# Plans and gathers two items ahead, and a new order on TensorE, in the expert part of a chunked-attention, gMLP and MoE block

**Profile.** One profiled execution on the slowest core, in us unless ns is written; L12 is line 12 of the kernel. 1 busy time (PEld: TensorE's weight loads), 2 busy tenths in 40 slices (PEclk: granted clock), 3 DMA queues, 4 the chain that ended last, 5 costly groups with the idle time before them and its releaser, 6 DMA issues.

```text
span 1607.4 us, 24267 instructions
## 1 busy us (share of the span) xinstructions
PE 1404.7 (87%) x7992; PEld 703.1 (44%) x7993; DVE 484.4 (30%) x1346; ACT 237.7 (15%) x399; POOL 133.6 (8%) x142
## 2 busy tenths in 40 slices
PE   6999999997889899898999889979878886999965
PEld 5997666686233233333433323323322232443421
DVE  6734443343323222122222322232131122112221
ACT  3422564222010000000000000000000000000000
POOL 2000001000110111000011000100100100001010
PEclk9999999998899999999999999999998998999987
DMA  9330022264579998979788999999999999988770
GB/s 295 106 106 27 14 92 83 79 263 186 201 292 411 410 413 338 395 276 393 275 324 331 409 415 416 404 415 416 410 410 415 416 409 416 415 334 320 260 280 16
DMA packets 95754, 477.49 MB, mean 297 GB/s; under 512 B 8680, under 2 KB 33160, under 8 KB 45016
## 3 DMA queue, kind: packets, MB, share of 16 engines
q1 hardware_dynamic: 83168, 446.72, 69.4%
q0 software_dynamic: 11664, 29.51, 6.9%
q10 hardware_dynamic: 872, 0.57, 0.1%
HBM read 461.68 MB, written 15.09 MB: 297 GB/s over the span
## 4 chain that ended last, share of the span: by engine, by line
PE 55%; DMA 36%; DVE 4%; issue 3%; ACT 0%; DVEq 0%; SPq 0%; POOLq 0%; POOL 0%; ACTq 0%
DMA ring<-in_w_gate_up_dram 24%; PE PJ L1492 19%; PE SBK L1492 11%; DMA ring<-in_w_down_dram 9%; PE PJ L1280 9%; PE PJ L1323 7%; PE PJ L1332 3%; DMA work<-h_rows,plan_i 3%; PE TT L1530 2%; PE TT L1386 1%; PE SBK L1363 1%; PE TT L1373 1%; PE SBK L1476 1%; DVE work L1147 1%; DVE work L1149 0%
## 5 line engine op out<-in xcount | busy, mean ns | idle before, releaser
L1492 PE MATMUL PJ<-ring,work 128*64 128x512 f32 (+2 forms) x3264 | 640.0, 547 | 65.7 <-DMA ring<-in_w_gate_up_dram 56.2
L1492 PEld LDWEIGHTS PJ<-ring,work 128*64 128x64 f32 (+2 forms) x3264 | 213.7, 136 | 439.5 <-issue 361.9
L1492 PE MATMUL SBK<-ring,work 128*64 128x512 f32 (+2 forms) x1632 | 305.0, 531 | 4.7 <-DVE work L1156 4.6
L1492 PEld LDWEIGHTS SBK<-ring,work 128*64 128x64 f32 (+2 forms) x1632 | 108.6, 135 | 204.9 <-issue 184.7
L1118 DVE COPY work<-PJ 128x256 f32<-128x256 f32 (+1 forms) x66 | 29.4, 488 | 416.3 <-PE PJ L1492 416.3
L509 POOL DMA_INDIRECT out_dram<-work,plan_i x42 | 66.6, 1585 | 1007.7 <-issue 653.8
L724 ACT ACTIVATE work<-PJ 128x256 f32<-128x256 f32 (+1 forms) x66 | 25.4, 436 | 539.4 <-PE PJ L1492 539.4
L1045 DVE TENSOR_REDUCE plan_w<-SBK 128x2 f32<-128x6 f32 x34 | 5.6, 164 | 308.5 <-PE SBK L1465 308.5
L742 ACT ACTIVATE work<-SBK,plan_w 128x512 f32<-128x512 f32 (+2 forms) x42 | 27.7, 680 | 384.6 <-PE SBK L1492 384.6
L1530 PE MATMUL TT<-ident,work 128*128 128x128 f32 x332 | 57.3, 321 | 30.8 <-DVE work L1149 26.4
L1280 PE MATMUL PJ<-w_hi,hT_hi 128*128 128x256 f32 x256 | 73.5, 287 | 0.0
(11 more groups left out here) (226 smaller groups left out, 1245.3 us busy)
## 6 DMA issues: line engine op xcount, KB each, us to landing
ring<-in_w_gate_up_dram SPq DMA_DIRECT2D x264, 1024.0 KB, 7.3
ring<-in_w_down_dram SPq DMA_DIRECT2D x132, 1024.0 KB, 7.3
raw<-in_w_in_dram SPq DMA_DIRECT2D x18, 1024.0 KB, 10.0
raw<-in_w_out_dram SPq DMA_DIRECT2D x4, 1024.0 KB, 7.0
work<-in_x_dram SPq DMA_DIRECT2D x4, 512.0 KB, 5.2
raw<-in_w_branch_b_dram SPq DMA_DIRECT2D x2, 1024.0 KB, 5.2
work<-rel_rows POOLq DMA_DIRECT2D x8, 256.0 KB, 3.7
raw<-in_w_branch_a_dram SPq DMA_DIRECT2D x2, 1024.0 KB, 5.6
```

The costliest lines, as they stand in the source:

```text
L1492: ins = mm(dst[j * b:(j + 1) * b, off + col:off + col + n], lhs[:, off + c * P + j_in * b:off + c * P + (j_in + 1) * b], w[:, j * W + col: ...
```

**Old kernel.**

| what | value |
|---|---|
| time, median of 3 (lowest to highest) | 1608.14 us (1602.11 to 1608.66) |
| the profiled execution's own time | 1609.12 us |
| span of the profile | 1607.4 us |
| granted TensorE clock, mean | 0.94 |
| TensorE busy | 1404.7 us (87%) |
| VectorE busy | 484.4 us (30%) |
| ScalarE busy | 237.7 us (15%) |
| moved by DMA | 477.49 MB, mean 297 GB/s |

**Reference program.**

```python
def moe(h, router_w, router_b, w_gate_up, b_gate_up, w_down, b_down):
    logits = (h @ router_w + router_b).astype(jnp.float32)
    top_v, top_i = lax.top_k(logits, TOP_K)          # 4 of 32 experts for each of 512 tokens
    probs = jax.nn.softmax(top_v, axis=-1)
    ...
    def expert_block(args):                          # xb: the rows of one block, e: its expert
        xb, e = args
        gu = xb @ w_gate_up[e] + b_gate_up[e]        # 1024 -> 2048
        return clamped_swiglu(gu) @ w_down[e] + b_down[e]   # 1024 -> 1024
    ...
    y_assign = y_slots[dest] * w_sorted[:, None]
    return jnp.zeros((T, D), h.dtype).at[tok_sorted].add(y_assign)

def reference(...):
    ...
    x = x + merged @ w_out[l]                        # attention, spatial gating, merge
    h2 = rms_norm(x, norm2_g[l]).reshape(B * S, D)
    x = x + moe(h2, ...)
```

**Modification.** The plan and the gather of an item are made two items ahead instead of one, with a third pair of plan columns, and the plan's sums have a PSUM place of their own. TensorE's order in item i becomes: one or two middle gate-up chunks, the plan of i+2, the late chunks, the turning in of i+1, round 0 of the transposes, chunk 0 of i+1, round 1, the early chunks of i+1 (chunk 1, or 1 and 2), the down part of i. A form for at most 32 rows is added, with four column groups in place of two. The additional items get the same order of turning in.

```diff
-    SIZES = {64: [(64, 0)], 96: [(64, 0), (32, 512)], 128: [(128, 0)]}
-
-    ROUNDS = {64: [(0, 0, 256), (0, 256, 256)], 96: [(0, 0, 512), (1, 0, 256)], 128: [(0, 0, 512), (0, 512, 512)]}
+    SIZES = {32: [(32, 0)], 64: [(64, 0)], 96: [(64, 0), (32, 512)], 128: [(128, 0)]}
+
+    ROUNDS = {32: [(0, 0, 256)], 64: [(0, 0, 256), (0, 256, 256)], 96: [(0, 0, 512), (1, 0, 256)], 128: [(0, 0, 512), (0, 512, 512)]}
...
             with eng.If(count < 65):
-                body(64)
+                with eng.If(count < 33):
+                    body(32)
+                with eng.Else():
+                    body(64)
+                eng.nop()
...
+        def per_round(size):
+
+            return 2 // len(ROUNDS[size])
+
+        def through_round(item, size, n_):
+            return item * 2 + per_round(size) * (n_ + 1)
...
-                if j in (0, KD - 1, SLOTS - 1):
-                    sp.wait_ge({0: first_used, KD - 1: gu_ready, SLOTS - 1: yd_ready}[j], i + 1)
+                if j < KD:
+                    sp.wait_ge(up_used, i * KD + (j + 1))
                 else:
-                    sp.wait_ge(chunk_used, i * (SLOTS - 3) + (j if j < KD else j - 1))
+                    sp.wait_ge(down_used, i * (SLOTS - KD) + (j - KD + 1))
...
+            gather(load(pool, N_AT + 2, S), 2)
             scatter(load(pool, N_AT, S), 0, first=True)
-            with pool.Fori(1, E - 1) as i:
-                n, nn = load(pool, i + N_AT, S), load(pool, i + (N_AT + 1), S)
-                gather(nn, i + 1)
+            with pool.Fori(1, E - 2) as i:
+                n, ahead = load(pool, i + N_AT, S), load(pool, i + (N_AT + 2), S)
+                gather(ahead, i + 2)
                 scatter(n, i)
...
+            def start_item(i, base):
                 dve.wait_ge(plan_taken, i)
-                dve.wait_ge(plan_ready, i + 1)
+                dve.wait_ge(plan_ready, i + 2)
                 shift_plan(base, 0)
-                dve.wait_ge(gathered, i * 32 + 32)
+                dve.wait_ge(gathered, i * 32 + 2 * 32)
                 settle(dve)
-                by_rows(dve, nn, lambda size: plan(i + 1, size, i + 1, base, 2))
+
+            with dve.Fori(1, E - 2) as i:
+                base = i * STEP + B1
+                n, nn, ahead = (load(dve, i + (N_AT + k), S) for k in range(3))
+                start_item(i, base)
+                by_rows(dve, ahead, lambda size: plan(i + 2, size, i + 2, base, 4))
                 by_rows(dve, n, lift(i))
                 by_rows(dve, nn, turned_in(i + 1))
-                by_rows(dve, n, finish(i, i, base, 3))
+                by_rows(dve, n, finish(i, i, base, 5))
                 take_plan(i)
...
+            EARLY = {32: 3, 64: 3, 96: 2, 128: 2}
+            MIDDLE = {32: 4, 64: 4, 96: 4, 128: 3}
+
+            def up_early(item):
+                return lambda size: up(item, list(range(1, EARLY[size])))(size)
+
+            def up_middle(item):
+                return lambda size: up(item, list(range(EARLY[size], MIDDLE[size])))(size)
+
+            def up_late(item):
+                return lambda size: up(item, list(range(MIDDLE[size], KD)))(size)
...
-            def turn(item):
+            def turn(item, rounds=(0, 1)):
 
                 def go(size):
-                    for n_, (blk, c0, w) in enumerate(ROUNDS[size]):
-                        o = SIZES[size][blk][1] + c0
-                        pe.wait_ge(gs_ready, item * 2 + (n_ + 1))
-                        pe.wait_ge(us_ready, item * 2 + (n_ + 1))
-                        if n_ and size != 64:
+                    pe.wait_ge(plan_ready, item + 3)
+                    for n_ in rounds[:len(ROUNDS[size])] if rounds[0] < len(ROUNDS[size]) else ():
+                        blk, c0, w = ROUNDS[size][n_]
+                        pe.wait_ge(gs_ready, through_round(item, size, n_))
+                        pe.wait_ge(us_ready, through_round(item, size, n_))
+                        if n_ and size > 64:
                             pe.wait_ge(turned_read, item * 2 + n_)
                         for at, src in zip(turned_at(size, n_), (gs, us)):
                             for c in range(0, w, P):
-                                pair = o + c // (2 * P) * 2 * P
+                                col = c0 + c
+                                pair = SIZES[size][blk][1] + col // (2 * P) * 2 * P
                                 last = nc.tensor.transpose(TT[:, at + c:at + c + P],
-                                                           every_other(src[:, pair:pair + 2 * P], c // P % 2), ident[:])
-                        last.then_inc(turned, 1)
+                                                           every_other(src[:, pair:pair + 2 * P], col // P % 2), ident[:])
+                        last.then_inc(turned, per_round(size))
...
+                    pe.wait_ge(xT_ready, item + 2)
...
             def item(i, n, nn):
 
-                by_rows(pe, n, up(i, [1]))
+                by_rows(pe, n, up_middle(i))
+                plan(i + 2)
+                by_rows(pe, n, up_late(i))
                 pe.wait_ge(y_ready, i)
-                plan(i + 1)
-                by_rows(pe, n, up(i, [2, 3, 4, 5, 6, 7]))
                 by_rows(pe, nn, turn_in(i + 1))
-                by_rows(pe, n, turn(i))
+                by_rows(pe, n, turn(i, [0]))
+
+                pe.wait_ge(gs_ready, i * 2 + 2)
+                pe.wait_ge(us_ready, i * 2 + 2)
                 by_rows(pe, nn, up(i + 1, [0]))
+                by_rows(pe, n, turn(i, [1]))
+                by_rows(pe, nn, up_early(i + 1))
                 by_rows(pe, n, down(i))
...
             n = load(pe, N_AT + E - 1, S)
-            by_rows(pe, n, up(E - 1, [1]))
+            by_rows(pe, n, up_middle(E - 1))
+            plan(E + 1)
+            by_rows(pe, n, up_late(E - 1))
             pe.wait_ge(y_ready, E - 1)
-            plan(E)
-            by_rows(pe, n, lambda size: [step(size) for step in (
-                up(E - 1, [2, 3, 4, 5, 6, 7]), turn(E - 1), down(E - 1))])
+            by_rows(pe, rows_left(pe, 0), turn_in(E))
+            by_rows(pe, n, lambda size: [step(size) for step in (turn(E - 1), down(E - 1))])
             n_extra = load(pe, NX_AT, EXTRA)
             with pe.Fori(0, EXTRA) as b:
                 with pe.If(b < n_extra):
                     n = rows_left(pe, b)
+                    by_rows(pe, n, up(b + E, list(range(6))))
+                    plan(b + (E + 2))
                     pe.wait_ge(y_ready, b + E)
                     settle(pe)
-                    by_rows(pe, n, turn_in(b + E))
-                    pe.wait_ge(xT_ready, b + (E + 1))
-                    plan(b + (E + 1))
+                    by_rows(pe, rows_left(pe, b + 1), turn_in(b + (E + 1)))
                     by_rows(pe, n, lambda size: [step(size) for step in (
-                        up(b + E, list(range(KD))), turn(b + E), down(b + E))])
+                        up(b + E, [6, 7]), turn(b + E), down(b + E))])
```

More of the change, by code:

```diff
@@ L287, in block_kernel @@
         gathered, xg_turned, xT_ready = sem("gathered"), sem("xg_turned"), sem("xT_ready")
[L288 to L291, removed]
+        up_used, down_used, gs_ready, us_ready, turned, turned_read, g_ready, s_ready, hh_ready = (sem(n) for n in
+            ("up_used", "down_used", "gs_ready", "us_ready", "turned", "turned_read", "g_ready", "s_ready", "hh_ready"))
+        y_ready, scattered = sem("y_ready"), sem("scattered")
+        plan_taken = sem("plan_taken")
         weights_turned, wTe_ready, bd_in, bias_added, biased = (sem(n) for n in
@@ L526, in _ @@
                 pool.dma_start(out_rows[t * P:(t + 1) * P, :], x2[:, t, :]).then_inc(out_stored, 16)
+            gather(load(pool, N_AT + 2, S), 2)
             scatter(load(pool, N_AT, S), 0, first=True)
-            with pool.Fori(1, E - 1) as i:
-                n, nn = load(pool, i + N_AT, S), load(pool, i + (N_AT + 1), S)
-                gather(nn, i + 1)
+            with pool.Fori(1, E - 2) as i:
+                n, ahead = load(pool, i + N_AT, S), load(pool, i + (N_AT + 2), S)
+                gather(ahead, i + 2)
                 scatter(n, i)
             pool.wait_ge(routed, 1)
-            gather(rows_left(pool, 0), E)
-            scatter(load(pool, N_AT + E - 1, S), E - 1)
+            for b in range(2):
+                gather(rows_left(pool, b), E + b)
+                scatter(load(pool, N_AT + E - 2 + b, S), E - 2 + b)
             n_extra = load(pool, NX_AT, EXTRA)
@@ L538, in _ @@
                 with pool.If(b < n_extra):
-                    n, nn = rows_left(pool, b), rows_left(pool, b + 1)
-                    gather(nn, b + (E + 1))
+                    n, ahead = rows_left(pool, b), rows_left(pool, b + 2)
+                    gather(ahead, b + (E + 2))
                     scatter(n, b + E)
@@ L543, in _ @@
                     pool.nop()
-            pool.wait_ge(gathered, n_extra * 32 + (E + 1) * 32)
+            pool.wait_ge(gathered, n_extra * 32 + (E + 2) * 32)
```

(64 more changed lines are left out.)

82 lines of the change are left out of this document (44 added, 38 removed).

**After the run.** The edit cost 5.1% of the run time.

The kernel after takes 1687.77 us, median of 4 runs (1687.19 to 1688.44); the kernel before took 1606.11 us beside it. The ratio is 1.0511, with a 95% interval of 1.0485 to 1.0537: 5% slower. The span of the profiled execution went from 1607.4 to 1685.5 us.

A forecast was written before the change was run, and what follows sets the result against it. Weight stream and TensorE with its waits limit the expert loop in turns. Gains 27 + 8 + 9 + 9 + 5 less 5 us make 53 us: 1555 us, range 1533 to 1588.

The forecast's parts named there:

- the sum's cost side: Whole kernel: two more branches by size in each item and a plan waiting for the earlier gather cost about 5 us.
- The removed waits: Expert loop: wait for gathered rows, 14.7 us, and wait between two rounds of transposes, 12.3 us, both go; 27 us.
- the first TensorE-bound stretch: Expert loop at 700 to 800 us: 314 GB/s, TensorE busy 92 of 100 us and setting the pace; removed waits count.
- an item of at most 32 rows: Expert loop, first stretch paced by TensorE: a light item of this size may add some 5 us of gain.
- the form for 32 rows: Additional item: four column groups halve its 15.7 and 8.8 us; 12 us, counted as 9 at three chances in four.
- The saturated stretch: Expert loop, about 900 to 1400 us: the weight stream is the limit, so time removed there buys nothing.
- a danger in the saturated stretch: Sixteen items: chunks ahead of the down part free ring slots later; 4 us lost each gives about 1620 us; slower 0.04.
- The end: Last large items and the additional item: three gains of 8, 9 and 9 us.
- four large items: Near the end of the expert loop: the shorter wait between transposes gives back about 2 us each, 8 us.
- turning the additional item's rows early: Gap before the additional item's gate-up, 1552.8 to 1563.3 us: rows already turned, so about 9 us goes.

**Why the prediction was wrong.**

The prediction forecast 1555 us, 53 us faster; the kernel became 82 us slower. Most of it was said of the expert loop, and there the direction was right. The step that failed is the sum's cost side: it charged 5 us for all that the larger program costs, in branches and a later plan, and had no term for the rounds that each engine skips behind the work. That cost was 113 us.

**The main cause: VectorE's fourteen empty rounds at the very end.** There is one additional item, but each engine's loop over additional items has fifteen rounds. In the kernel after nothing computes behind the last output transfer at 1560.6 us, and the program ends at 1685.5 us. In the kernel before it ended 13.7 us behind that transfer. With VectorE's loop alone cut to one round the kernel took 1575.4 us, 1.9% faster than before; with the loops of all other engines cut to one round and VectorE's left at fifteen it took 1691.9 us. So the tail belongs to VectorE. With 64 never executed instructions ahead of VectorE's loop, which only move it, the end came 11.9 us behind the last output transfer, so the tail costs 124.9 - 11.9 = 113 us. An empty round itself is longer than a fourteenth of that: in the trace it takes 9.5 us, and the fourteen fill the 133 us from VectorE's last instruction to the end, the first 8 us of them beside the last work of the other engines.

**What VectorE does in them: it fetches its program.** From 1566 us to the end 64 packets of an instruction queue move 0.52 MB, five packets for each empty round; with only the never executed 64 instructions and their test added ahead of the loop no packet moves there and the kernel took 1573.9 us. The packets' own time is less than the round's: 1.9% of 16 engines over 120 us, for 64 packets, is 0.57 us each, 2.9 us of 9.5. What VectorE waits for in the rest the trace does not show. The Trainium skill's page "Runtime: NRT & Kernel Launch", section "Instruction fetch mechanics", says that an engine prefetches its program in sequence and that "A taken branch whose target isn't in the current 2-page window forces a DMA fetch of the target page before execution can continue". The trace agrees in kind, with five packets in each round of 9.5 us. The same section of the Trainium skill puts the instruction memory of most engines at 512 instructions. By that alone a body of 528 instructions, in which a skipped round jumps from one end to the other, would be suspect; the kernel before with such a body took 1603.2 us and showed no tail. The measurement decides: length alone is not the trigger. Making the kernel before agree with the kernel after in length and place of the loop did not bring the tail in either (1600.6 us), so the exact condition is open. Shown are the engine, the cost of a round, the traffic, and that moving the loop removes both.

**The removed waits.** The prediction took 27 us from the first TensorE-bound stretch: 14.7 us for gathered rows and 12.3 us between rounds of transposes. Both did go, to nothing and to 1.0 us. By the moments at which an item's result is scaled, the stretch gave more, 43 us between the 4th and the 13th item (from 14.9 us late against the kernel before to 27.8 us early). In it TensorE's idle time fell by 17 us, since new waits of 15.7 us took the place of 32.8, and its busy time fell by 26 us, from 318.3 to 292.8, for which the sum had only 5 us, from an item of at most 32 rows. Part of the 26 us is the granted clock, 0.94 before and 0.99 after: gate-up matmuls of the same shape took 641 ns before and 599 after, transposes of results 341 and 295, transposes of rows 340 and 281. By these means the clock gave some 12 us, an estimate from the busy time of the groups (111.8, 19.5 and 9.5 us before); no run isolates it. The item of at most 32 rows did come, and with the form for 32 rows it was 4.6 us shorter than without (21.6 against 26.2 us), but the next item was scaled at the same time in both kernels, as TensorE then waited for weights.

**The saturated stretch.** This is the stretch in which the weight transfers are the limit, from about 900 us. The prediction said that time removed there buys nothing. It also cut into what was won before it: TensorE's wait for gate-up weights over the expert loop rose from 56.2 to 95.6 us, and between the 13th and the 28th item 9 of the 28 us were lost again, 7 of them by the 14th. That step lacked a term: a gain carried into a stretch in which the stream is the limit is worth only what the stream itself is ahead.

**The start, a missing term.** The first item's result is scaled 8 us later, the fourth's 15 us. The chain of the kernel before, then that of the kernel after (start, length, what):

```profile
440.03 5.49 PE PJ L1492 x48
...
450.29 3.21 PE PJ L1492 x8
453.49 5.77 PE SBK L1492 x48
```

```profile
441.44 1.22 DVE x L1191
...
444.05 0.87 DVE work L1057 x4
...
445.15 0.35 PE TT L1494 x8
...
445.63 7.08 PE PJ L1521 x48
...
457.48 3.65 PE PJ L1521 x16
461.13 0.61 issue
461.74 10.97 PE SBK L1521 x96
```

A third plan now stands ahead of the last gate-up chunks of item 0 (5.6 us, 440.0 to 445.6), and the early chunks ahead of its down part add 3.65 us. The down part, which frees ring slots, starts at 461.7 instead of 453.5 us. From 440 to 480 us the transfers fall from 283 to 220 GB/s. The prediction had looked at chunks placed ahead of the down part only as a danger in the saturated stretch, with 1620 us as the outcome; there the rate stayed at 413 GB/s, and the cost fell at the start.

**The end.** The prediction took 26 us here: 8 for four large items, 9 for turning the additional item's rows early, 9 for the form for 32 rows. The stretch gave 14 us. The four large items gave 7, near the 8. The additional item gave the other 7, not 18. Its gate-up began 2.9 us behind the item before it, where some 10.5 us lay between before the change (1552.8 to 1563.3 us); it had at most 32 rows, and its gate-up fell from 15.7 to 8.4 us and its down part from 8.8 to 6.5. That is 7.6 + 9.6 us, close to the forecast 9 + 9. But 7.4 us now lie inside its gate-up (1534.7 to 1542.2 us): TensorE makes the plan of a later item and turns in the rows of the next one, neither of which exists here, with two gaps of 2.6 and 2.9 us in which it waited for nothing that the profile shows. And between gate-up and down part lie 7.1 us instead of 3.9. With the form for 32 rows left out altogether the kernel took 1575.1 us, the same as the 1575.4 us of the kernel with the form and VectorE's loop cut: the form brings nothing that can be told from noise. TensorE's unexplained waits ahead of gate-up matmuls rose from 8.1 us to 17.6 with the form and to 10.7 without it, where 5 us had been put down for branches and a later plan together; no run isolates the branches.

**In sum.** The last output transfer comes 33 us earlier against 53 forecast, and behind it stand 111 us that the sum did not hold. With VectorE's loop cut to one round the kernel took 1575.4 us, which lies inside the forecast range, but at 29 us of gain instead of 53: even without the tail the sum would have been right in part by luck, since the busy time that fell was not in it and the losses at the start, in the saturated stretch and inside the additional item were not either.

**What to carry to other kernels.**

A loop with a fixed number of rounds, most of them skipped, is not free: before growing its body, count the skipped rounds on each engine, and after the change look at what lies between the last output transfer and the end of the span. A tail without instructions and with traffic in an instruction queue was here an engine fetching its program; bound the loop for one engine at a time to find which, and move the loop to see whether its place matters. Time won ahead of a stretch in which the transfers are the limit is partly taken back there; here a plan and two chunks placed ahead of the step that frees buffers delayed the stream at the start.

**What the runs showed of the hardware that was not expected.**

- An empty round of a skipped loop body took VectorE 9.5 us in the kernel after, with five packets of 8 KB in an instruction queue each; in the kernel whose loop lay some 66 instructions further on all fourteen ended within 11.9 us of the last output transfer.
- The same kernel work took 1687.8 or 1573.9 us with never executed instructions and their test as the only difference, 7%.
- A never executed stretch of 300 instructions inside the body of the kernel before cost nothing (1603.2 us).
- TensorE's waits marked "issue" ahead of gate-up matmuls were 8.1 us before, 10.7 with the new order and three forms by size, 17.6 with four; whether the branches make them was not isolated.
- With TensorE's gaps in the first stretch down from 32.8 to 15.7 us, its granted clock there rose from 0.94 to 0.99, and gate-up matmuls of one shape went from 641 to 599 ns.
